# Two-layer trunk on 8 cores: the order of TensorE's attention step, with more buffers and V's place moved

## The diff under test

TensorE's step is put in another order: the first fill part goes ahead of the complement product, the third goes behind the prefix sums, the next step's even logits come behind it, and both value products close the step. The weight tiles get a second pair of buffers (`N_AB`), the odd exponential and the logarithm a third buffer each (`N_E1`, `N_SP`), and the second buffer of the gate exponential gets a place of its own. The space comes from spilling 10 tiles of the stream and not 3; ScalarE and VectorE wait for the spill ahead of the loop. In the list of projections the ones of V come at other steps (2 and 3, 7 and 8, 13 and 14, 16 and 17, where they were at 5 and 6, 8 and 9, 11 and 12, 14 and 15).

```diff
-SPILL = 3
+SPILL = 10
+N_AB, N_E0, N_E1, N_SP, N_G = 2, 3, 3, 3, 2
...
-REST = [('k', 0), ('k', 1), ('q', 0), ('q', 1), ('k', 2), ('v', 0), ('k', 3), ('v', 1),
-        ('q', 2), ('v', 2), ('q', 3), ('v', 3), ('z', 0), ('z', 1), ('z', 2), ('z', 3)]
+REST = [('k', 0), ('q', 0), ('v', 0), ('q', 1), ('k', 1), ('k', 2), ('v', 1), ('q', 2),
+        ('q', 3), ('z', 0), ('k', 3), ('v', 2), ('z', 1), ('v', 3), ('z', 2), ('z', 3)]
...
+    ab += [sb(f"ab{i}", [128, 2, TT], BF16, ax) for i in range(2, 2 * N_AB)]
+    E1 += [sb(f"E1_{i}", [128, 2, TT], F32, ax) for i in range(2, N_E1)]
+    spb += [sb(f"spb{i}", [128, 2, TT], BF16, ax) for i in range(2, N_SP)]
+    G = [gb] + [sb(f"gb{i}", [128, 2, TT], F32, ax) for i in range(1, N_G)]
...
         for n in range(NT + 2):
+            pe_fill(e, n, 0)
             if n >= 2:
                 pe_comp(e, n - 2)
-            pe_fill(e, n, 0)
             if n < NT:
                 pe_qk(e, n, 1)
...
             pe_fill(e, n, 1)
             if 1 <= n <= NT:
                 pe_tri(e, n - 1)
+            pe_fill(e, n, 2)
+            if n + 1 < NT:
+                pe_qk(e, n + 1, 0)
             if n >= 2:
                 pe_av(e, n - 2, 1)
-            if n + 1 < NT:
-                pe_qk(e, n + 1, 0)
-            pe_fill(e, n, 2)
             if n >= 2:
                 pe_av(e, n - 2, 0)
...
+        e.wait_ge(d_xs, 16)
+        e.wait_ge(v_xh, 2 * NC_ * NTT)
         for n in range(NT + 2):
             t_done, _, _ = fill_step(n - 2)
...
-        if par == 1 and n >= 2:
-            e.wait_ge(v_as, n - 1)
+        if par == 1 and n >= N_E1:
+            e.wait_ge(v_as, n - N_E1 + 1)
...
-        if n >= 2:
-            e.wait_ge(p_cum, n)
+        if n >= N_SP:
+            e.wait_ge(p_cum, n - N_SP + 2)
...
-        if n >= 1:
-            e.wait_ge(p_avs, n)
+        if n >= N_AB:
+            e.wait_ge(p_avs, n - N_AB + 1)
...
-        if n >= 1:
-            e.wait_ge(p_ave, n)
+        if n >= N_AB:
+            e.wait_ge(p_ave, n - N_AB + 1)
```

More of the change, by code:

```diff
@@ L82 @@
 LOADS = sorted(((c, nm) for c in range(1, NC_) for nm in 'kqvz'), key=lambda s: ready(s[0] - 1, s[1]))
-G_MOVE = (NC_ - 2) * NS + 14
 OUT0 = ((0, 1), (2, 3), (4,), (5, 6, 7))
@@ L238, in build_program @@
     Vt2 = [sb(f"Vt{i}", [128, 16, 128], BF16, a1) for i in range(2)]
-    at_y7 = a1[0] + (NC_ - 1) * S * 2
     y1 = sb("y1", [128, NC_, S], BF16, a1)
@@ L249, in build_program @@
     VA2 = [sb(f"VA{i}", [128, 16, 64], BF16, ax) for i in range(2)]
+    ab += [sb(f"ab{i}", [128, 2, TT], BF16, ax) for i in range(2, 2 * N_AB)]
+    E0 += [sb(f"E0_{i}", [128, 2, TT], F32, ax) for i in range(3, N_E0)]
+    E1 += [sb(f"E1_{i}", [128, 2, TT], F32, ax) for i in range(2, N_E1)]
+    spb += [sb(f"spb{i}", [128, 2, TT], BF16, ax) for i in range(2, N_SP)]
+    G = [gb] + [sb(f"gb{i}", [128, 2, TT], F32, ax) for i in range(1, N_G)]
     cx = sb("cx_sb", [128, NXB * 128], BF16, ax)
@@ L258, in build_program @@
     xc = sb("xc", [128, NC_, TT], BF16, [at_wsl])
-    gb_y = sb("gb_y", [128, 2, TT], F32, [at_y7])
-    gb_w = sb("gb_w", [128, 2, TT], F32, [at_wsl])
     kq0 = [KT2[0], QT2[0]]
[L264 to L267, removed]
     def xap(c, tt):
@@ L708, in pe_tri @@
             for a, b in halves(j) if h == 0 else [(lo, TT)]:
-                ins = e.matmul(ps[:, 2 + h, a:b], tri, spb[n % 2][:, h, a:b], start=(j == 1), stop=True, skip_group_check=True)
+                ins = e.matmul(ps[:, 2 + h, a:b], tri, spb[n % N_SP][:, h, a:b], start=(j == 1), stop=True, skip_group_check=True)
         if j >= 0:
@@ L713, in pe_tri @@
                 e.wait_ge(d_cx, 16)
-            ins = e.matmul(ps[:, 3, s0:s0 + 128], tri64, spb[n % 2][:, 1, s0:s0 + 128], start=False, stop=True, skip_group_check=True)
+            ins = e.matmul(ps[:, 3, s0:s0 + 128], tri64, spb[n % N_SP][:, 1, s0:s0 + 128], start=False, stop=True, skip_group_check=True)
         ins.then_inc(p_cum, 1)
@@ L721, in pe_comp @@
             for h in range(2):
-                ins = e.matmul(ps[:, 2 + h, lo:TT], comp, spb[n % 2][:, h, lo:TT], start=False, stop=True, skip_group_check=True)
+                ins = e.matmul(ps[:, 2 + h, lo:TT], comp, spb[n % N_SP][:, h, lo:TT], start=False, stop=True, skip_group_check=True)
             if j >= 0:
                 s0, q0 = shared(j)
-                sp1 = spb[n % 2][:, 1, s0:s0 + 128]
+                sp1 = spb[n % N_SP][:, 1, s0:s0 + 128]
                 e.matmul(ps[:, 2, q0:q0 + 128], ones_h0, sp1, start=False, stop=True, skip_group_check=True)
@@ L749, in pe_av @@
                 p0 = 64 * h
-                ins = e.matmul(ps[p0:p0 + 64, 4, a:b], Vt2[c % 2][:, 2 * sk + par, p0:p0 + 64], ab[par][:, h, a:b],
+                ins = e.matmul(ps[p0:p0 + 64, 4, a:b], Vt2[c % 2][:, 2 * sk + par, p0:p0 + 64], ab[2 * (n % N_AB) + par][:, h, a:b],
                                start=(j == 1 and par == 1), stop=(sk == 0 and par == 0), skip_group_check=True)
@@ L756, in pe_av @@
                 V = Vt2[c % 2][0:64, 2 * sk + par, 0:64] if h == 0 else VA2[c % 2][64:128, 2 * sk + par, :]
-                ins = e.matmul(ps[p0:p0 + 64, 4, q0:q0 + 128], V, ab[par][p0:p0 + 64, 1, s0:s0 + 128],
+                ins = e.matmul(ps[p0:p0 + 64, 4, q0:q0 + 128], V, ab[2 * (n % N_AB) + par][p0:p0 + 64, 1, s0:s0 + 128],
                                start=False, stop=(sk == 0 and par == 0), skip_group_check=True)
@@ L950, in act_e @@
         e.wait_ge(p_qk, 2 * n + par + 1)
-        if par == 0 and n >= 3:
-            e.wait_ge(v_ae, n - 2)
-        if par == 1 and n >= 2:
-            e.wait_ge(v_as, n - 1)
-        dst = E0[n % 3] if par == 0 else E1[n % 2]
+        if par == 0 and n >= N_E0:
+            e.wait_ge(v_ae, n - N_E0 + 1)
+        if par == 1 and n >= N_E1:
+            e.wait_ge(v_as, n - N_E1 + 1)
+        dst = E0[n % N_E0] if par == 0 else E1[n % N_E1]
         e.activation(out=used(dst[:], j), in_=used(ps[:, 0:2, :], j), func=AF.Exp).then_inc(a_e, 1)
@@ L965, in act_sp @@
                 e.wait_ge(d_wsb[i], 16 * len(ROUNDS) // RD)
-        if n >= 2:
-            e.wait_ge(p_cum, n)
-        e.activation(out=used(spb[n % 2][:], j), in_=used(E1[n % 2][:], j), func=AF.Ln).then_inc(a_sp, 1)
+        if n >= N_SP:
+            e.wait_ge(p_cum, n - N_SP + 2)
+        e.activation(out=used(spb[n % N_SP][:], j), in_=used(E1[n % N_E1][:], j), func=AF.Ln).then_inc(a_sp, 1)
     def act_g(e, n):
@@ L972, in act_g @@
         e.wait_ge(p_cum, n + 1)
[L973 to L983, removed]
+        if n >= N_G:
+            e.wait_ge(v_as, n - N_G + 1)
+            e.wait_ge(v_ae, n - N_G + 1)
+        e.activation(out=used(G[n % N_G][:], j), in_=used(ps[:, 2:4, :], j), func=AF.Exp, scale=-1.0).then_inc(a_g, 1)
     def dve_program():
@@ L1035, in dve_program @@
             dve_take(e, t)
+        e.wait_ge(d_xs, 16)
+        e.wait_ge(a_ln, 2 * NTT)
         for n in range(NT + 4):
@@ L1177, in dve_take @@
                 e.wait_ge(g_xadd, 32)
-            if c == NC_ - 1:
-                e.wait_ge(v_ae, G_MOVE)
             e.tensor_tensor(y1[:, c, cols], ps[:, b, :], lnv[a % 2][:], ALU.mult).then_inc(v_f, 1)
@@ L1193, in dve_u @@
             e.wait_ge(v_p, n)
-        e.tensor_scalar(used(U0[:], j), used(E0[n % 3][:], j), 1.0, 1.0, ALU.add, ALU.mult).then_inc(v_u, 1)
+        e.tensor_scalar(used(U0[:], j), used(E0[n % N_E0][:], j), 1.0, 1.0, ALU.add, ALU.mult).then_inc(v_u, 1)
     def dve_p(e, n):
@@ L1199, in dve_p @@
         e.wait_ge(v_u, n + 1)
-        e.scalar_tensor_tensor(used(E1[n % 2][:], j), used(E1[n % 2][:], j), 1.0, used(U0[:], j),
+        e.scalar_tensor_tensor(used(E1[n % N_E1][:], j), used(E1[n % N_E1][:], j), 1.0, used(U0[:], j),
                                ALU.add, ALU.mult).then_inc(v_p, 1)
@@ L1206, in dve_as @@
         e.wait_ge(v_p, n + 1)
-        if n >= 1:
-            e.wait_ge(p_avs, n)
-        e.scalar_tensor_tensor(used(ab[1][:], j), used(E1[n % 2][:], j), -1.0, used(gbuf(n)[:], j), ALU.add, ALU.mult).then_inc(v_as, 1)
+        if n >= N_AB:
+            e.wait_ge(p_avs, n - N_AB + 1)
+        e.scalar_tensor_tensor(used(ab[2 * (n % N_AB) + 1][:], j), used(E1[n % N_E1][:], j), -1.0, used(G[n % N_G][:], j), ALU.add, ALU.mult).then_inc(v_as, 1)
     def dve_ae(e, n):
         j = step_info(n)[3]
-        if n >= 1:
-            e.wait_ge(p_ave, n)
-        e.tensor_tensor(used(ab[0][:], j), used(E0[n % 3][:], j), used(gbuf(n)[:], j), ALU.mult).then_inc(v_ae, 1)
+        if n >= N_AB:
+            e.wait_ge(p_ave, n - N_AB + 1)
+        e.tensor_tensor(used(ab[2 * (n % N_AB)][:], j), used(E0[n % N_E0][:], j), used(G[n % N_G][:], j), ALU.mult).then_inc(v_ae, 1)
     def dve_y1(e, n):
```

## The computation

```
logits = einsum('bhtd,bhsd->bhts', q, k) * SB_SCALE
log_keep = where(mask, log_sigmoid(-logits), 0)          # mask: s < t
later    = cumsum(log_keep, reverse=True) - log_keep
a        = where(mask, exp(log_sigmoid(logits) + later), 0)
out      = einsum('bhts,bhsd->bhtd', a, v)
x        = x + (o * silu(z)) @ w_out
x        = x + (p @ ple_w) * sigmoid(x @ ple_gate_w)     # ends each layer
```

## Where the time went without the edit

| what | value |
|---|---|
| median of 3 runs | 1181.17 us (1179.88 to 1181.81) |
| the profiled execution | 1179.58 us; span of its slowest core 1178.5 us |
| TensorE matmul busy | 1071.0 us (91%) |
| VectorE busy | 908.7 us (77%) |
| ScalarE busy | 846.4 us (72%) |
| chain that ended last | TensorE 62%, ScalarE 14%, issue 10%, VectorE 8% |

### One profiled run, no edit

How to read it: one execution, slowest core, us unless ns; L and a number is a source line. 1 busy time by engine, 2 the same in 40 slices (tenths; PEclk the granted TensorE clock), 3 DMA queues, 4 the chain that set the end, 5 groups by cost and what they waited for, 6 DMA issues and landing times.

```text
span 1178.5 us, 23328 instructions; the slowest of 8 cores (1172.4 to 1178.5 us)
## 1 busy us (share of the span) xinstructions
PE 1071.0 (91%) x6460; PEld 470.2 (40%) x6576; DVE 908.7 (77%) x1212; ACT 846.4 (72%) x1211; POOL 178.3 (15%) x224
## 2 busy tenths in 40 slices
PE   4979999998979999989989989999999998999997
PEld 1324434443345334434434434434434433333443
DVE  4766867434548998998998998998998998895332
ACT  2443332357649999899999999999999998795222
POOL 3004554276400000000000000000000000002335
PEclk9989999999989999999999999999999996899999
DMA  8996666541010000000000000000000007202223
GB/s 163 211 239 163 171 172 163 134 114 24 28 38 3 21 21 11 13 21 11 13 22 10 12 22 11 13 21 10 13 21 10 4 4 125 46 1 81 72 73 116
DMA packets 76476, 71.24 MB, mean 60 GB/s; under 512 B 47424, under 2 KB 63936, under 8 KB 75456
## 3 DMA queue, kind: packets, MB, share of 16 engines
q1 hardware_dynamic: 72176, 46.85, 14.7%
q0 software_dynamic: 3744, 22.55, 10.0%
q10 hardware_dynamic: 432, 0.35, 0.1%
HBM read 67.36 MB, written 17.56 MB: 72 GB/s over the span
## 4 chain that ended last, share of the span: by engine, by line
PE 62%; ACT 14%; issue 10%; DVE 8%; DMA 4%; POOL 1%; ACTq 0%; DVEq 0%; SPq 0%; POOLq 0%
PE ps L636 9%; PE ps L607 8%; PE ps L561 8%; ACT E L957 6%; PE ps L685 5%; PE ps L750 5%; PE ps L709 4%; ACT spb L968 4%; PE ps L671 4%; PE ps L587 3%; DMA Win<-a_w_in 3%; PE ps L632 3%; PE ps L604 2%; PE ps L722 2%; PE ps L691 2%
## 5 line engine op out<-in xcount | busy, mean ns | idle before, releaser
L957 ACT ACTIVATE E<-ps 128x1024 f32<-128x1024 f32 (+2 forms) x320 | 292.3, 913 | 35.8 <-PE ps L695 28.1
L1200 DVE SCALAR_TENSOR_TENSOR E<-E,U 128x1024 f32<-128x1024 f32 (+2 forms) x160 | 169.7, 1061 | 20.2 <-ACT E L957 17.7
L968 ACT ACTIVATE spb<-E 128x1024 bf16<-128x1024 f32 (+2 forms) x160 | 152.6, 954 | 2.8 <-DVE E L1200 2.6
L685 PE MATMUL ps<-QT,KT 64*128 64x512 bf16 (+2 forms) x640 | 113.3, 347 | 22.5 <-ACT E L957 18.3
L561 PE MATMUL ps<-xh,Win 128*128 128x512 bf16 x502 | 121.4, 395 | 12.1 <-DVE xh L1074 9.0
L750 PE MATMUL ps<-ab,Vt 128*64 128x512 bf16 (+3 forms) x704 | 117.7, 346 | 1.4 <-DVE ab L1210 0.2
L1194 DVE TENSOR_SCALAR U<-E 128x1024 f32<-128x1024 f32 (+2 forms) x160 | 99.0, 619 | 3.3 <-ACT E L957 3.3
L421 POOL DMA_DIRECT2D xh<-b_w_out x1 | 0.6, 567 | 660.9 <-PE ps L636 660.9
L444 POOL TENSOR_SCALAR wsb<-wst,vecs_sb 128x256 bf16<-128x256 f32 x128 | 78.5, 616 | 130.2 <-DMA wst<-w_kv 94.8
L709 PE MATMUL ps<-spb,cstb 128*128 128x512 bf16 (+3 forms) x324 | 76.4, 319 | 21.8 <-ACT spb L968 19.8
L1210 DVE SCALAR_TENSOR_TENSOR ab<-E,gb_y 128x1024 bf16<-128x1024 f32 (+1 forms) x67 | 78.3, 1169 | 20.7 <-ACT gb_y L983 16.4
(11 more groups left out here) (120 smaller groups left out, 1986.5 us busy)
## 6 DMA issues: line engine op xcount, KB each, us to landing
wst<-w_kv SPq DMA_DIRECT2D x64, 128.0 KB, 3.0
wst<-b_w_in SPq DMA_DIRECT2D x64, 128.0 KB, 2.9
outT<-xT_sb SPq DMA_DIRECT2D x32, 256.0 KB, 2.3
xT_sb<-xT POOLq DMA_DIRECT2D x3, 2048.0 KB, 54.5
Win<-a_w_in POOLq DMA_DIRECT2D x8, 512.0 KB, 20.2
xT_sb<-xT SPq DMA_DIRECT2D x4, 512.0 KB, 9.6
Wout<-a_w_out POOLq DMA_DIRECT2D x1, 2048.0 KB, 47.0
Wgate<-ple_gate_w POOLq DMA_DIRECT2D x1, 2048.0 KB, 75.7
```

The source lines that it names most:

```text
L685: ins = e.matmul(ps[:, h, lo:TT], KT2[c % 2][p0:p0 + 64, sk * 256 + par:sk * 256 + 256:2], QT2[c % 2][p0:p0 + 64, qt * TT + lo:(qt + 1) * ...
L957: e.activation(out=used(dst[:], j), in_=used(ps[:, 0:2, :], j), func=AF.Exp).then_inc(a_e, 1)
L968: e.activation(out=used(spb[n % 2][:], j), in_=used(E1[n % 2][:], j), func=AF.Ln).then_inc(a_sp, 1)
L1200: e.scalar_tensor_tensor(used(E1[n % 2][:], j), used(E1[n % 2][:], j), 1.0, used(U0[:], j), ALU.add, ALU.mult).then_inc(v_p, 1)
```

## Forecast, written ahead of the run

Three engines were taken as nearly full, the holding one changing with the step. Half of about 32 us of ScalarE's waits was expected back: 1181 - 16 = 1165 us, range 1148 to 1184 us.

## On the chip

Faster: a run takes 0.59% less time than it did.

The changed kernel takes 1173.6 us (median of 6 runs, 1172.01 to 1175.15) beside 1180.53 us before: a ratio of 0.9941, 95% interval 0.993 to 0.9952. That is 7 us, where 16 us were forecast; the time itself lies in the stated range. All ratios here leave out runs in which some cores were slowed down.

The account below looks back on a forecast made before the run.

Parts of the forecast that it names:

- half of the 32 us back: Attention loop: ScalarE's waits for masked logits and prefix sums, about 32 us over 670 us; half expected back, 16 us.
- The window of "full steps": Attention loop, stretch of 31.00 us read as full steps: VectorE busy 30.17 us, ScalarE 29.45, TensorE only 27.97.
- V in masked steps for a relief: Masked steps: V's projections give TensorE half a part per step, there where TensorE holds (busy 16.68 of 17.00 us).
- TensorE's order: Loop step: value products last moves two of 0.34 us away; a 0.65 us fill part takes TensorE's wait for the bank.
- The buffers: Second pair of weight buffers: lets value products come late; hardly a wait for the old pair, so alone brings nothing.
- The larger spill: Spill of 2.5 MB for 0.77 MB: about 15 us of transfer each way, beside work that doesn't need it.
- The way to slower: 64 masked steps: even logits 0.31 us later behind a fill part, 20 us, so 1201 us; chance of slower 0.15.

## Looking back

### Why the gain was less than half of the forecast

**The main cause of the gain is V's place in the list of projections.** With that list alone put back the kernel took 1.0008 times the time before (0.9999 to 1.0017), and with that list alone new, 0.995 (0.9936 to 0.9964); the whole change gave 0.9941. Both of these kernels kept the larger spill and the second gate buffer, so those do not make the gain. ScalarE's work in a channel (20 steps of the loop) is 84.0 us before and after, and its idle time fell from 5.1 to 3.9 us; in full steps with a projection's passes it has no gap at all (0.00 of 5.18 us before). V's projections have no passes on ScalarE. Before, two of V's four projections left it without passes in masked steps, the ones that touch the diagonal (6 and 7, 12 and 13), where it then idled 1.47 and 1.48 us. Now three of the four leave it so in full steps, where a step without passes saves over a microsecond (3.95 us in place of 5.15). In one channel the two masked pairs grew by getting passes back, from 7.19 and 7.10 to 9.18 and 8.67 us; a full pair without passes takes 7.6 to 7.9 us, and two full steps with them take 10.3 us.

That is not all of it. With V's second and third projection one step later than in the changed kernel, three of the four still left ScalarE without passes in full steps, and most of the gain was gone: 0.9987 (0.9978 to 0.9997). The pairs without passes then took 8.0, 7.9 and 8.5 us. VectorE idles 0.08 us or less in every step of such pairs, in both kernels, and no run took work from it there, so what sets their length stays open.

**The step that failed: "half of the 32 us back".** The prediction counted 22.7 us in 480 us for which ScalarE waits for masked logits and prefix sums, scaled them to 32 us, and set the likely gain at half. That term was too large. In the same 480 us these waits fell to 21.1 us only: for the prefix sums from 9.1 to 6.5 us, while those for logits, its largest part, rose from 13.6 to 14.6 us. A wait that it did not count went away, 2.7 us for VectorE to be done with a buffer that the even exponential writes. Of ScalarE's whole idle time 1.1 to 1.2 of 5.1 us per channel came back, less than a quarter, and in six channels only, those that use the new list: they took 527.7 us for 534.8 us, and the rest of the loop 180.4 for 180.7.

A reading behind it missed too. The window of "full steps" in which the prediction has VectorE as the fullest engine (30.17 of 31.00 us) begins, by ScalarE's steps, with 4.89 us of masked ones, and 1.20 of the 1.55 us for which ScalarE idles in it lie there. In its full steps alone ScalarE is the fuller one, with 28.25 of 28.60 us for VectorE's 27.45.

The prediction took V in masked steps for a relief, since TensorE was full there. In step 2 that came true (ScalarE's idle time fell from 0.71 to 0.08 us), but steps 3 and 4 went from 0.19 to 1.41 us together. Of these 1.22 us, 0.67 us are a wait in a hand-over. There is one pair of logits banks. The odd logits wait until the even exponential has read them, and the odd exponential waits for these logits. TensorE in step 3 of the changed kernel:

```profile
720.24 0.34 PE L680 MATMUL ps<-QT,KT 64*128 64x384 bf16 x2 [0.74 <-ACT E L954]
720.51 0.24 PE L686 MATMUL ps<-QT,KT 64*64 64x128 bf16 x2
720.69 0.23 PE L688 MATMUL ps<-cstb 128*128 128x128 bf16 x1
720.75 0.27 PE L690 MATMUL ps<-cstb 128*128 128x256 bf16 x1
```

The even exponential ends at 719.19 + 0.91 = 720.10 us, the masked odd logits run from 720.24 to 721.02, and the odd exponential starts at 721.18: 1.08 us in which ScalarE has a logarithm of 0.52 us and nothing else. A projection's pass of about 0.6 us stands in just that place when the step has one; V takes it away. With a pass there (step 3 of before) ScalarE idled 0.18 us in the step, without one 0.98. TensorE is itself waiting in this step (0.74 us), so here the half part that V saves it is worth nothing. With the small and the mask matmuls of those logits left out, which spoils the result, the wait fell from 0.67 to 0.23 us, the idle time of steps 3 and 4 from 1.41 to 0.84 us, and the kernel to 0.991 of the time before (0.9894 to 0.9926). The remaining waits in step 4, for full logits or for VectorE, were not followed further. The same gap stands in the kernel before, in its steps 7 and 13, which V then left without a pass; step 7:

```profile
740.96 0.92 ACT L957 ACTIVATE E<-ps 128x896 f32<-128x896 f32 x1
741.77 0.52 ACT L968 ACTIVATE spb<-E 128x384 bf16<-128x384 f32 x1
742.96 0.92 ACT L957 ACTIVATE E<-ps 128x896 f32<-128x896 f32 x1 [0.67 <-PE ps L695]
```

The Trainium skill says in "Perfetto Trace Analysis", Optimization Strategy, that the same gap coming back on the engine that should be full can mean that there is not enough SBUF or PSUM for the next tile. The trace agrees so far: 0.67 us, twice in a channel before the change and once after, in the step where V has taken the passes away, and it hangs on the one pair of banks. Whether a second pair would close it is not shown, as it was not tried; in this loop the eight banks are all in use.

VectorE, busy without a gap in step 3, looked like the limit and was not: with 0.8 us of its work there left out, the making of the even weights, the step stayed at 3.60 us and the kernel at 0.994.

**A shift did not win that loss back.** With V's first projection one step later than in the changed kernel, ScalarE's idle time in steps 3 and 4 fell by 1.1 us, and 1.1 us came back in steps 2, 5 and 6; the ratio was 0.9938 (0.992 to 0.9956).

**TensorE's order** was to use a wait of TensorE for the bank. That wait was not filled: it doubled, from 13.5 to 28.5 us in 480 us. With the old order in the changed kernel it was 18.7 us, so about 10 us of the 15 come with the order and the other 5 with V's place. Nothing was won by the order: with the old one the ratio was 0.9946.

**The buffers**: a second pair of weight buffers alone was to bring nothing. So it was: with V's new place and the old order the kernel took 0.995 with the old numbers of buffers and 0.9946 with the new. But with the new order they are needed. Without them VectorE waited 27.1 us in 480 us for value products, where it is 3.4 us with them, and the kernel took 1.0012 of the time before. Order and buffers together are two changes that cancel, within what these runs can tell.

**The larger spill** was put at about 15 us each way beside other work. It took 9.7 us out and 12.2 us back; the loop started at the same time (348.1 us for 348.3), and what follows the loop grew by 0.5 us at most.

**The way to slower** (even logits 0.31 us later in 64 masked steps, 20 us) did not come: ScalarE's wait for logits was 14.6 us with the new order and 15.3 with the old, in 480 us. A trace of it is left where only the list was put back: in steps 7 and 13 ScalarE idled 1.16 and 1.10 us, where it was 0.97 and 0.92 before, and in step 2 it idled 0.54 us, where it was 0.71.

### What to carry to other kernels

Where two engines hand one buffer to and fro, independent work that stands between the two uses can hide the hand-over; before work is moved out of a step, look in the timeline at which gap it covered there. An engine that is busy all through a step need not be the one that holds it: take a piece of its work away and see whether the step gets shorter. A reordering that needs more buffers should be timed without the other parts of the change, since here order and buffers only paid for each other.

### What the runs showed of the hardware

In step 3 of the changed kernel it took 0.14 us from the end of the exponential to the first matmul that waited for it, and 0.16 us from the end of the last matmul to the exponential that waited for it; the ends of matmuls are modelled by the profile. Of the 1.08 us for which the pair of banks was in TensorE's hands 0.30 us were thus hand-over, and 0.78 us were matmuls. Step 7 of the kernel before has the same 0.67 us of wait.
